# SSD pipeline of a hybrid decoder step: weighted inputs and the scaling of C moved from GpSimd to VectorE

## The chip, the cores and the metric

One core of one Trainium2 chip runs the whole program in one launch. The metric is the device time of that launch in microseconds (us), as a median of runs. In profiles the engines are called PE (TensorE), PEld (its weight loads), DVE (VectorE), ACT (ScalarE), POOL (GpSimd) and SP (SyncE, which here only issues DMAs).

## What is computed

One layer of a decoder trunk for a prompt of 1024 positions and 8 sample sequences: a half-step feed-forward block, a mixing block (sparse attention beside a Mamba-2 SSD branch), and a second half-step feed-forward block. The change lies in the SSD branch alone, whose scan over chunks of 128 positions is, cut to what matters:

```python
def step(h, inp):                                   # one chunk; h is the state of a group
    xc, dtc, Bc, Cc = inp
    acs = jnp.cumsum(dtc * Ar, axis=1)
    decay = jnp.exp(jnp.where(tril, acs[:, :, None] - acs[:, None, :], -jnp.inf))
    xdt = xc * dtc[..., None]
    cb = jnp.einsum('blgn,bsgn->blsg', Cc, Bc)
    y_diag = jnp.einsum('blsg,blsgr,bsgrp->blgrp', cb, decay, xdt)
    y_off = jnp.einsum('blgn,bgrpn,blgr->blgrp', Cc, h, jnp.exp(acs))
    to_end = jnp.exp(acs[:, -1:] - acs)
    h_new = jnp.exp(acs[:, -1])[..., None, None] * h + jnp.einsum('bsgn,bsgr,bsgrp->bgrpn', Bc, to_end, xdt)
    return h_new, y_diag + y_off
```

There are 32 heads of 64 columns in 4 groups (8 heads, 512 columns each), a state of 128 per column, and 8 chunks. The 8 sample sequences each take one step of the same recurrence on a state that is read from and written back to memory.

## The kernel before

The program runs in phases that end with a barrier of all engines. Time steps (`time_steps`, L1416) makes the tables `dt`, `acs`, `te` (which is exp(acs at the chunk's end minus acs)) and `etot` for all chunks and heads. Two phases later `ssd_groups` (L1932) runs the scan as a software pipeline written out by hand: there are N = 4 groups x 8 chunks = 32 steps n, and each engine's program is a plain loop over iterations i that calls small functions on chunk i, i+1 or i+2. The order of each engine's work is the order of these calls, and semaphores tie the engines together.

For chunk n the work is:

- SP loads the chunk's inputs `st` (4 tiles of x, one of B, one of C), the gate `zt`, and `ab`, the row of acs copied to all partitions.
- PE `turn(n)` (L2064) transposes x into the PSUM tile `pX` (one buffer) and B into `pB`, and multiplies B by C into `pB`.
- ACT `copy(n)` takes `pB` to `bt`; ACT `decays(n)` makes `E` (exponentials of the decay, 128 x 8 heads x 128) and `Cs` (exp of acs, the same size, not for the first chunk of a group).
- DVE `enter(n)` (L2234) makes `xdt` = x times dt from `pX` (L2239), then the masked product `cbm` of C and B (L2243).
- POOL `weigh(n)` (L2202) makes `xw` = `xdt` times `te` (L2206), the inputs weighted to the chunk's end; POOL `scale(n)` (L2208) multiplies `Cs` by C in place (L2211).
- DVE `weigh(n)` multiplies `E` by `cbm` (L2268).
- PE `through(n)` (L2074) adds the chunk to the state in `pH` from `xw` and `bt`, then makes the output `pY` from `E` with `xdt` and from `Cs` with the state `hT`.
- DVE `states(n)` adds the faded state to `pH` (`hT`, L2254), `skip(n)` makes y (L2274), `fade(n+1)` makes the faded state `hd` = `hT` times `etot` (L2258), `gate(n)` multiplies y by `zt` (L2263).
- ACT `square`, PE `total`, ACT `roots` and DVE `inverse` and `normalise` make the group norm, once a group.

Beside it run the sample sequences in 32 units m, two iterations late: ACT `decay(m)` scales four states `H` by their decay, DVE `update(m)` adds the input to them (L2284), POOL `read(m)` (L2213) multiplies them by C into `T` (L2218), SP stores them, and one iteration later DVE `reduce(m)` sums `T` (L2291).

In one iteration i DVE calls, in order: `enter(i+2)`, `states(i)`, `weigh(i+1)`, `skip(i)`, `fade(i+1)`, `gate(i)`, `update(i-2)`, `reduce(i-3)`, and in some iterations `inverse` or `normalise`. POOL calls `weigh(i+2)`, `scale(i+1)`, `read(i-2)`. Neither `scale` nor `fade` is called for the first chunk of a group. `xdt` and `xw` have three buffers, `E` and `Cs` two.

Of the kernel before, what the change touches and what calls it, by code (L numbers as in the profile page):

```python
# [12 lines left out]
P = 128  # L13
# [6 lines left out]
TB = SEQ // P  # L20
# [24 lines left out]
ALU = mybir.AluOpType  # L45
# [37 lines left out]
UP = 1  # L83
# [1332 lines left out]
def time_steps(nc, d, o, scr, tok, dt, te, etot, acs, upper, ident, constants):  # L1416
# [3 lines left out]
    with Phase(nc, "ts") as ph:  # L1420
# [9 lines left out]
        negated, turned, moved, stored = (ph.sem(n) for n in ("negated", "turned", "moved", "stored"))  # L1430
        r_in, negabs, exped, logged, ch_s, mm, ex, zero = (ph.sem(n) for n in ("r_in", "negabs", "exped", "logged", "ch", "mm", "ex", "zero"))
# [56 lines left out]
        @block.vector  # L1488
        def _(dve):
            ch = Chain(dve, ch_s)  # L1490
            dve.wait_ge(r_in, UP + 48)
            ch.link(nc.vector.memset(v[:, TB], 0.0))
            ch.link(nc.vector.tensor_tensor(v[:, 0:TB], raw[:, 0:TB], bc(0), ALU.add))
            ch.link(nc.vector.tensor_tensor(v[0:NB, TB], raw[0:NB, TB], rows[0:NB, 0], ALU.add))

            nc.vector.scalar_tensor_tensor(out=e[:], in0=v[:], scalar=-1.0, in1=v[:], op0=ALU.mult, op1=ALU.min).then_inc(negabs, 1)
            dve.wait_ge(exped, UP + 2)
            ch.link(nc.vector.tensor_scalar(u[:], e[:], 1.0, None, ALU.add))
            dve.sem_inc(negabs, 1)
            ch.link(nc.vector.tensor_scalar(r[:], u[:], -1.0, None, ALU.add))  # L1500
            dve.wait_ge(logged, UP + 1)
            ch.link(nc.vector.tensor_scalar(u[:], r[:], 0.0, None, ALU.is_equal))
            ch.link(nc.vector.tensor_tensor(r[:], r[:], u[:], ALU.add))
            ch.link(nc.vector.reciprocal(r[:], r[:]))
            ch.link(nc.vector.tensor_tensor(l[:], l[:], r[:], ALU.mult))
            ch.link(nc.vector.tensor_tensor(l[:], l[:], u[:], ALU.add))
            ch.link(nc.vector.tensor_tensor(l[:], l[:], e[:], ALU.mult))
            ch.link(nc.vector.scalar_tensor_tensor(out=dt[:], in0=v[:], scalar=0.0, in1=l[:], op0=ALU.max, op1=ALU.add))
            ch.link(nc.vector.scalar_tensor_tensor(out=dtA[:, 0:TB], in0=dt[:, 0:TB], scalar=-1.0, in1=bc(1),
                                                   op0=ALU.mult, op1=ALU.mult))  # L1510
            ch.link(nc.vector.scalar_tensor_tensor(out=dtA[:, TB], in0=dt[:, TB], scalar=-1.0, in1=rows[:, 1],
                                                   op0=ALU.mult, op1=ALU.mult))
            dve.wait_ge(zero, UP + 1)
            dve.sem_inc(mm, 1)
            dve.wait_ge(mm, UP + 2)
            f = lambda a: a[:].rearrange("p c h -> p (c h)")
            ch.link(nc.vector.tensor_copy(f(acs), ps[:, 0, 0:TB * SH]))
            dve.sem_inc(negated, 1)
            ch.link(nc.vector.tensor_tensor(f(te), ps[:, 1, 0:TB * SH], f(acs), ALU.subtract))
            dve.sem_inc(ex, 1)  # L1520
            dve.wait_ge(turned, UP + 1)
            nc.vector.tensor_copy(turn[:], pAc).then_inc(moved, 1)
            dve.wait_ge(turned, UP + 2)
            nc.vector.tensor_copy(steps[:], pSt).then_inc(moved, 1)


def dense_pairs():
# [404 lines left out]
def ssd_groups(nc, d, o, scr, h, S, dt, te, etot, acs, upper, dskip, nssd, smc, zsm, ones, ident):  # L1932


    R, PD = SH // SG, DI // SH
    GW, GT = R * PD, 4
    N, UNITS = SG * TB, SG * GT * 2
    RS, RZ, RH, HB = 4, 3, 4, NB // 2
    LAG = 2
    with Phase(nc, "sg") as ph:  # L1940
# [122 lines left out]
        def _(pe):  # L2063
            def turn(n):  # L2064
                q = n % RS
                pe.wait_ge(st_in[q], UP + 16 * (n // RS + 1))
                pe.wait_ge(x_dt, UP + n)
                pe.wait_ge(copied, UP + n)
                for t in range(GT):
                    nc.tensor.transpose(pX[:, t * P:(t + 1) * P], st[:, q, t], ident[:])  # L2070
                nc.tensor.transpose(pB[:, 0:P], st[:, q, GT], ident[:])
                nc.tensor.matmul(pB[:, P:2 * P], st[:, q, GT], st[:, q, GT + 1], start=True, stop=True).then_inc(turned, 1)

            def through(n):  # L2074
                pe.wait_ge(copied, UP + n + 1)
                pe.wait_ge(x_w, UP + n + 1)
                pe.wait_ge(hup, UP + n)
                nc.tensor.matmul(pH[:], bt[:, n % 3, 0:P], xw[:, n % 3], start=True, stop=True).then_inc(h_mm, 1)
                pe.wait_ge(weighed, UP + n + 1)
                pe.wait_ge(c_s, UP + later(n))  # L2080
                pe.wait_ge(skipped, UP + n - 1) if n >= 2 else pe.wait_ge(rows_m, UP + 1)
                first = n % TB == 0
                for t in range(GT):
                    for k in range(1 if first else 2):
                        for x in range(2):
                            r = 2 * t + x
                            lhs, rhs = (xdt[:, n % 3], E[:, n % 2, r]) if k == 0 else (hT[:, (n - 1) % 2], Cs[:, n % 2, r])
                            m = nc.tensor.matmul(pY[PD * x:PD * (x + 1), n % 2, t * P:(t + 1) * P], lhs[:, r * PD:(r + 1) * PD], rhs,
                                                 start=k == 0, stop=first or k == 1)
                            if t == GT - 1 and (first or k == 1):  # L2090
                                m.then_inc(yd[x], 1)
# [107 lines left out]

        @block.gpsimd  # L2200
        def _(pool):
            def weigh(n):  # L2202
                pool.wait_ge(x_dt, UP + n + 1)
                if n >= 3:
                    pool.wait_ge(h_mm, UP + n - 2)
                nc.gpsimd.tensor_tensor(v3(xw[:, n % 3]), v3(xdt[:, n % 3]), wide(te, n), ALU.mult).then_inc(x_w, 1)  # L2206

            def scale(n):  # L2208
                pool.wait_ge(grown, UP + later(n))
                pool.wait_ge(turned, UP + n + 1)  # L2210
                nc.gpsimd.tensor_tensor(Cs[:, n % 2], Cs[:, n % 2], st[:, n % RS, GT + 1].unsqueeze(1).to_broadcast([P, R, P]),  # L2211
                                        ALU.mult).then_inc(c_s, 1)

            def read(m):
                pool.wait_ge(updated, UP + m + 1)
                if m >= 2:
                    pool.wait_ge(reduced, UP + m - 1)
                nc.gpsimd.tensor_tensor(T[:, m % 2], H[:, m % RH], bc[:, m // GT % 2, 1], ALU.mult).then_inc(multd, 1)  # L2218

            weigh(0)  # L2220
            weigh(1)
            for i in range(N + LAG):
                if i + 2 < N:
                    weigh(i + 2)
                if i + 1 < N and (i + 1) % TB:
                    scale(i + 1)
                if 0 <= i - LAG < UNITS:
                    read(i - LAG)

        @block.vector  # L2230
        def _(dve):
            ch = Chain(dve, ch_s)

            def enter(n):  # L2234
                dve.wait_ge(turned, UP + n + 1)
                if n >= 3:
                    wait_y(dve, n - 2)
                    dve.wait_ge(x_w, UP + n - 2)
                nc.vector.tensor_tensor(v3(xdt[:, n % 3]), v3(pX[:]), wide(dt, n), ALU.mult).then_inc(x_dt, 1)  # L2239
                if n >= 2:  # L2240
                    dve.wait_ge(weighed, UP + n - 1)
                dve.wait_ge(copied, UP + n + 1)
                nc.vector.tensor_tensor(cbm[:, n % 2], bt[:, n % 3, P:2 * P], upper[:], ALU.mult).then_inc(cb_m, 1)  # L2243

            def states(n):
                dve.wait_ge(h_mm, UP + n + 1)
                dve.wait_ge(h_d, UP + later(n))
                wait_y(dve, n)
                if n % TB == 1 and n > TB:
                    dve.wait_ge(ssm_saved, UP + 16 * (n // TB))  # L2250
                if n % TB == 0:
                    nc.vector.tensor_copy(hT[:, n % 2], pH[:]).then_inc(hup, 1)
                else:
                    nc.vector.tensor_tensor(hT[:, n % 2], hd[:, n % 2], pH[:], ALU.add).then_inc(hup, 1)  # L2254

            def fade(n):
                dve.wait_ge(hup, UP + n)
# [7 lines left out]
            def weigh(n):  # L2265
                dve.wait_ge(exped, UP + n + 1)
                dve.wait_ge(cb_m, UP + n + 1)
                nc.vector.tensor_tensor(E[:, n % 2], E[:, n % 2], cbm[:, n % 2].unsqueeze(1).to_broadcast([P, R, P]), ALU.mult).then_inc(weighed, 1)  # L2268
# [50 lines left out]
            for i in range(N + LAG + 1):  # L2319
# [3 lines left out]
                    states(i)  # L2323
                if i + 1 < N:
                    weigh(i + 1)
                if i < N:
                    skip(i)
                if i + 1 < N and (i + 1) % TB:
# [673 lines left out]
```

## Time and profile before

| what | value |
|---|---|
| median of 3 runs | 4206.62 us (4206.62 to 4208.69) |
| the profiled execution, its own time | 4201.92 us |
| its span in the profile | 4200.1 us |
| PE busy over the span | 3763.9 us (90%) |
| DVE busy over the span | 1980.0 us (47%) |
| ACT busy over the span | 922.1 us (22%) |
| POOL busy over the span | 357.5 us (9%) |
| `ssd_groups` in the span | 2097 to 2400 us |
| PE, DVE, ACT, POOL busy in 2097 to 2400 | 212.3, 273.3, 214.7, 165.5 us |

The busy shares of the whole span mix phases that have different limits: PE leads in the feed-forward and projection phases, DVE in `ssd_groups`, which is 7% of the span. A phase is judged by its own window. A recorded instruction's time runs from its start to its end, waits for a port or an operand included, and neighbouring instructions of DVE overlap by some tens of ns, so the distance from one start to the next is what an instruction takes of an engine that never stops.

### The profile page before, as it was taken

Reading aid. Unit: us, or ns where it says so; the run is one execution under the profiler, and the core shown is the slowest. Engines: PE = TensorE matmul, PEld = TensorE weight load, DVE = VectorE, ACT = ScalarE, POOL = GpSimd, SP = SyncE. Lnnn points to the kernel's source line nnn. Section 1 sums busy time; section 2 is a strip of 40 time slices with the busy share of each in tenths; the row PEclk is TensorE's granted clock in tenths of the full one; section 3 lists DMA queues with packets and bytes.
Section 4 is the critical chain, followed back from the end, with each engine's and each line's share of the span. In section 5 each row is a group of like instructions: output and inputs, shape, how many; then the busy total and the mean of one; then the engine's idle time right before and its main releaser. Section 6 shows DMA issues by size and latency. Waiting matters only on the chain. (4 is left out here: it accounts for less than half of the span.)

```text
span 4200.1 us, 47795 instructions
## 1 busy us (share of the span) xinstructions
PE 3763.9 (90%) x17940; PEld 2933.7 (70%) x17940; DVE 1980.0 (47%) x4316; ACT 922.1 (22%) x1992; POOL 357.5 (9%) x372
## 2 busy tenths in 40 slices
PE   5999999987986799999867589789898799999996
PEld 3888888874652688888755456445565588888885
DVE  3444444441003888864379832245531344444444
ACT  2111111112003122222277500056300211111111
POOL 0000000000000000000056411254000000000000
PEclk8999999998987899999968689899989899999998
DMA  4333333215133222222267432200222122222221
GB/s 183 121 121 121 121 121 121 110 71 222 35 107 59 78 90 67 98 81 97 70 215 219 137 105 76 72 16 11 69 62 81 40 91 81 91 85 86 91 81 70
DMA packets 170788, 406.30 MB, mean 97 GB/s; under 512 B 25720, under 2 KB 102728, under 8 KB 148792
## 3 DMA queue, kind: packets, MB, share of 16 engines
q1 hardware_dynamic: 156712, 355.20, 25.1%
q10 hardware_dynamic: 10656, 27.07, 1.8%
q0 software_dynamic: 3200, 21.11, 1.4%
q8 instruction: 137, 2.24, 0.2%
q14 instruction: 83, 0.68, 0.1%
HBM read 335.35 MB, written 68.14 MB: 96 GB/s over the span
## 5 line engine op out<-in xcount | busy, mean ns | idle before, releaser
L572 ACT ACTIVATE f_u<-f_Y 128x258 f32<-128x258 f32 x408 | 157.3, 386 | 1101.1 <-PE f_Y L510 1101.1
L653 DVE TENSOR_TENSOR f_g<-f_u,f_Z 128x258 f32<-128x258 f32 x136 | 57.6, 423 | 390.8 <-PE f_Z L510 390.8
L737 PE MATMUL pja_ps<-h,pja_w 128*128 128x344 f32 x720 | 211.2, 457 | 27.4 <-DMA pja_w<-in_w_att 27.4
L737 PEld LDWEIGHTS pja_ps<-h,pja_w 128*128 128x128 f32 x720 | 138.2, 192 | 100.4 <-issue 30.1
L510 PE MATMUL f_Y<-h,raw 128*128 128x258 f32 x704 | 173.0, 390 | 33.6 <-PEq L111 33.6
L623 DVE TENSOR_TENSOR f_g<-f_u,f_X 128x258 f32<-128x258 f32 x136 | 57.6, 423 | 295.0 <-PE f_X L510 294.8
L510 PEld LDWEIGHTS f_Y<-h,raw 128*128 128x128 f32 x704 | 134.3, 193 | 61.6 <-issue 42.6
L510 PE MATMUL f_X<-h,raw 128*128 128x258 f32 x704 | 168.8, 383 | 0.0
L510 PE MATMUL f_Y<-f_tc,f_sums 128*128 128x258 f32 x704 | 167.5, 380 | 1.2 <-DVE f_sums L394 1.2
L510 PE MATMUL f_Y<-f_tc,raw 128*128 128x258 f32 x704 | 167.7, 380 | 0.9 <-ACT f_u L572 0.9
L510 PE MATMUL f_Y<-h,f_sums 128*128 128x258 f32 x704 | 167.6, 381 | 1.0 <-ACT f_u L572 1.0
L510 PE MATMUL f_Z<-h,f_sums 128*128 128x258 f32 x704 | 167.6, 380 | 0.1
L510 PE MATMUL f_Z<-f_tc,f_sums 128*128 128x258 f32 x704 | 167.5, 380 | 0.0
L1739 ACT ACTIVATE S<-dn_Y 128x258 f32<-128x258 f32 x168 | 64.4, 383 | 410.0 <-PE dn_Y L1679 410.0
L510 PEld LDWEIGHTS f_X<-h,raw 128*128 128x128 f32 x704 | 135.0, 192 | 20.0
L510 PEld LDWEIGHTS f_Y<-h,f_sums 128*128 128x128 f32 x704 | 133.1, 189 | 21.5 <-ACT f_u L572 1.8
L510 PEld LDWEIGHTS f_Y<-f_tc,f_sums 128*128 128x128 f32 x704 | 132.8, 189 | 22.0 <-issue 2.0
L510 PEld LDWEIGHTS f_Y<-f_tc,raw 128*128 128x128 f32 x704 | 133.1, 189 | 21.5 <-ACT f_u L572 1.8
L510 PEld LDWEIGHTS f_Z<-h,f_sums 128*128 128x128 f32 x704 | 133.1, 189 | 20.4 <-DVE f_g L632 0.6
L510 PEld LDWEIGHTS f_Z<-f_tc,f_sums 128*128 128x128 f32 x704 | 133.3, 189 | 19.8
L737 PE MATMUL mo_ps<-h,mo_w 128*128 128x344 f32 x384 | 113.9, 460 | 17.5 <-DMA mo_w<-in_w_out 17.5
L1163 PE MATMUL att_pS<-kT,att_qb 64*128 64x512 f32 (+3 forms) x384 | 92.0, 529 | 36.9 <-DMA att_qb<-scr_qk 23.9
(436 smaller groups left out, 7505.5 us busy)
## 6 DMA issues: line engine op xcount, KB each, us to landing
raw<-in_w_f1i SPq DMA_DIRECT2D x44, 1024.0 KB, 4.8
raw<-in_w_f2i SPq DMA_DIRECT2D x44, 1024.0 KB, 4.8
f_wa<-in_w_ada SPq DMA_DIRECT2D x14, 2048.0 KB, 9.8
dn_raw<-in_w_dense SPq DMA_DIRECT2D x28, 1024.0 KB, 5.9
raw<-in_w_f1o SPq DMA_DIRECT2D x16, 1024.0 KB, 4.7
sg_ab<-scr_acs SPq DMA_DIRECT2D x32, 512.0 KB, 5.3
raw<-in_w_f2o SPq DMA_DIRECT2D x16, 1024.0 KB, 4.8
scr_xc<-dn_cv SPq DMA_DIRECT2D x24, 512.0 KB, 4.0
```

The lines of the kernel that those rows point to most:

```text
L510: m = nc.tensor.matmul(bank[i % 2][:, 0:SUB], left[:, k], column(i, which, k), start=fresh and k == 0, stop=k == kp - 1, skip_group_check= ...
L572: nc.scalar.activation(u[:, i % 2, n], bank[i % 2][:, 0:SUB], ACT.Copy).then_inc(done, 1)
L623: nc.vector.tensor_tensor(g[:, i % 2, 0], u[:, i % 2, 0], X[i % 2][:, 0:SUB], ALU.add).then_inc(xread, 1)
L653: nc.vector.tensor_tensor(g[:, i % 2, 1], u[:, i % 2, 1], Z[i % 2][:, 0:SUB], ALU.add).then_inc(zread, 1)
L737: m = nc.tensor.matmul(ps[q][:, c, 0:NC], slots[:, q, k], rhs[:, k, c * NC:(c + 1) * NC], start=k == 0, stop=k == kt - 1)
L1163: v = nc.tensor.matmul(pS[:, x, c:e], qb[64 * x:64 * x + 64, b % 2, 4 * m + 2 * gp + p], kT[64 * x:64 * x + 64, m, c:e], start=True, stop= ...
L1739: nc.scalar.activation(u[:, i % 2, n], Y[i % 2][:, 0:SUB], ACT.Copy).then_inc(done, 1)
```

## The change

`te` is multiplied by `dt` once, in `time_steps`, so that `xw` can be made from `pX` directly, beside `xdt`, on DVE (`enter`). `scale` goes from POOL's program to DVE's, behind `weigh`. PE's `turn(n)` waits for `xw` instead of `xdt` before it overwrites `pX`, `through` waits for both, and `enter` waits for `h_mm` (the use of the old `xw`) where it waited for `xw`. POOL keeps `read` alone.

```diff
@@ time_steps, DVE
             nc.vector.tensor_copy(steps[:], pSt).then_inc(moved, 1)
+            dve.wait_ge(exped, UP + 5)
+            ch.link(nc.vector.tensor_tensor(te[:], te[:], dt[:, 0:TB], ALU.mult))
@@ ssd_groups, PE
             def turn(n):
                 q = n % RS
                 pe.wait_ge(st_in[q], UP + 16 * (n // RS + 1))
-                pe.wait_ge(x_dt, UP + n)
+                pe.wait_ge(x_w, UP + n)
                 pe.wait_ge(copied, UP + n)
             def through(n):
                 pe.wait_ge(copied, UP + n + 1)
                 pe.wait_ge(x_w, UP + n + 1)
+                pe.wait_ge(x_dt, UP + n + 1)
                 pe.wait_ge(hup, UP + n)
@@ ssd_groups, POOL
-            def weigh(n):
-                pool.wait_ge(x_dt, UP + n + 1)
-                if n >= 3:
-                    pool.wait_ge(h_mm, UP + n - 2)
-                nc.gpsimd.tensor_tensor(v3(xw[:, n % 3]), v3(xdt[:, n % 3]), wide(te, n), ALU.mult).then_inc(x_w, 1)
-
-            def scale(n):
-                pool.wait_ge(grown, UP + later(n))
-                pool.wait_ge(turned, UP + n + 1)
-                nc.gpsimd.tensor_tensor(Cs[:, n % 2], Cs[:, n % 2], st[:, n % RS, GT + 1].unsqueeze(1).to_broadcast([P, R, P]),
-                                        ALU.mult).then_inc(c_s, 1)
-
-            weigh(0)
-            weigh(1)
             for i in range(N + LAG):
-                if i + 2 < N:
-                    weigh(i + 2)
-                if i + 1 < N and (i + 1) % TB:
-                    scale(i + 1)
                 if 0 <= i - LAG < UNITS:
                     read(i - LAG)
@@ ssd_groups, DVE
                 if n >= 3:
                     wait_y(dve, n - 2)
-                    dve.wait_ge(x_w, UP + n - 2)
+                    dve.wait_ge(h_mm, UP + n - 2)
                 nc.vector.tensor_tensor(v3(xdt[:, n % 3]), v3(pX[:]), wide(dt, n), ALU.mult).then_inc(x_dt, 1)
+                nc.vector.tensor_tensor(v3(xw[:, n % 3]), v3(pX[:]), wide(te, n), ALU.mult).then_inc(x_w, 1)
+            def scale(n):
+                dve.wait_ge(grown, UP + later(n))
+                nc.vector.tensor_tensor(Cs[:, n % 2], Cs[:, n % 2], st[:, n % RS, GT + 1].unsqueeze(1).to_broadcast([P, R, P]),
+                                        ALU.mult).then_inc(c_s, 1)
                 if i + 1 < N:
                     weigh(i + 1)
+                    if (i + 1) % TB:
+                        scale(i + 1)
                 if i < N:
                     skip(i)
```

DVE's order in one regular iteration of `ssd_groups`, from the update of one sample unit to the update of the next, before:

```order
L2284 SCALAR_TENSOR_TENSOR sg_H<-sg_bc,sg_xd,sg_H 128x128 x4
L2291 TENSOR_REDUCE sg_ys<-sg_T 128x4
L2239 TENSOR_TENSOR sg_xdt<-sg_pX,dt 128x512
L2243 TENSOR_TENSOR sg_cbm<-sg_bt,upper 128x128
L2254 TENSOR_TENSOR sg_hT<-sg_hd,sg_pH 128x512
L2268 TENSOR_TENSOR sg_E<-sg_E,sg_cbm 128x1024
L2274 SCALAR_TENSOR_TENSOR h<-sg_st,dskip,sg_pY 128x128 x4
L2258 TENSOR_TENSOR sg_hd<-sg_hT,etot 128x512
L2263 TENSOR_TENSOR h<-h,sg_zt 128x4x128
```

The same stretch of DVE's program after the change (line numbers are those of the changed kernel):

```order
L2275 SCALAR_TENSOR_TENSOR sg_H<-sg_bc,sg_xd,sg_H 128x128 x4
L2282 TENSOR_REDUCE sg_ys<-sg_T 128x4
L2224 TENSOR_TENSOR sg_xdt<-sg_pX,dt 128x512
L2225 TENSOR_TENSOR sg_xw<-sg_pX,te 128x512
L2229 TENSOR_TENSOR sg_cbm<-sg_bt,upper 128x128
L2240 TENSOR_TENSOR sg_hT<-sg_hd,sg_pH 128x512
L2259 TENSOR_TENSOR sg_E<-sg_E,sg_cbm 128x1024
L2244 TENSOR_TENSOR sg_Cs<-sg_Cs,sg_st 128x1024
L2265 SCALAR_TENSOR_TENSOR h<-sg_st,dskip,sg_pY 128x128 x4
L2249 TENSOR_TENSOR sg_hd<-sg_hT,etot 128x512
L2254 TENSOR_TENSOR h<-h,sg_zt 128x4x128
```

Two rows are new: `xw` stands between `xdt` and `cbm`, and the product with `Cs` stands between `E` and y.

POOL's order over two regular iterations of `ssd_groups` before:

```order
L2218 TENSOR_TENSOR sg_T<-sg_H,sg_bc 128x512
L2206 TENSOR_TENSOR sg_xw<-sg_xdt,te 128x512
L2211 TENSOR_TENSOR sg_Cs<-sg_Cs,sg_st 128x1024
L2218 TENSOR_TENSOR sg_T<-sg_H,sg_bc 128x512
L2206 TENSOR_TENSOR sg_xw<-sg_xdt,te 128x512
L2211 TENSOR_TENSOR sg_Cs<-sg_Cs,sg_st 128x1024
```

After the change the whole phase on POOL is one row:

```order
L2209 TENSOR_TENSOR sg_T<-sg_H,sg_bc 128x512 x32
```

Only the 32 products of the sample states are left there.

## Rows read from the trace of the kernel before

**Rows 1.** Windows: stretch, length, busy us (instructions) by engine, PE clock, DMA share, GB/s.

```profile
2097.00:2397.00 300.00, 209.97 (x1601) 165.77 (x1602) 272.12 (x533) 214.67 (x523) 165.45 (x92) 0.74 0.64 201
2150.00:2224.00 74.00, 57.26 (x455) 45.01 (x457) 73.97 (x146) 63.68 (x154) 49.60 (x27) 0.79 0.74 232
```

**Rows 2.** Waits, 2100 to 2400 us: total us, times, longest.

```profile
PEld sg_pY L2088 <- issue: 67.0, 29, 3.3
```

**Rows 3.** Timeline of DVE, one regular iteration: start us, length us, line, operation.

```profile
2192.94 0.67 DVE L2239 TENSOR_TENSOR sg_xdt<-sg_pX,dt 128x512 f32<-128x512 f32 x1
2193.54 0.38 DVE L2243 TENSOR_TENSOR sg_cbm<-sg_bt,upper 128x128 f32<-128x128 f32 x1
2193.85 0.68 DVE L2254 TENSOR_TENSOR sg_hT<-sg_hd,sg_pH 128x512 f32<-128x512 f32 x1
2194.44 1.46 DVE L2268 TENSOR_TENSOR sg_E<-sg_E,sg_cbm 128x1024 f32<-128x1024 f32 x1
2195.83 1.11 DVE L2274 SCALAR_TENSOR_TENSOR h<-sg_st,dskip,sg_pY 128x128 f32<-128x128 f32 x4
2196.86 1.81 DVE L2258 TENSOR_TENSOR sg_hd<-sg_hT,etot 128x512 f32<-128x512 f32 x1
2198.59 0.68 DVE L2263 TENSOR_TENSOR h<-h,sg_zt 128x512 f32<-128x512 f32 x1
2199.20 1.13 DVE L2284 SCALAR_TENSOR_TENSOR sg_H<-sg_bc,sg_xd,sg_H 128x128 f32<-128x128 f32 x4
2200.25 0.67 DVE L2291 TENSOR_REDUCE sg_ys<-sg_T 128x4 f32<-128x512 f32 x1
2200.84 0.67 DVE L2239 TENSOR_TENSOR sg_xdt<-sg_pX,dt 128x512 f32<-128x512 f32 x1
```

**Rows 4.** Timeline of POOL, the same iteration.

```profile
2193.73 1.09 POOL L2206 TENSOR_TENSOR sg_xw<-sg_xdt,te 128x512 f32<-128x512 f32 x1
2194.79 3.33 POOL L2211 TENSOR_TENSOR sg_Cs<-sg_Cs,sg_st 128x1024 f32<-128x1024 f32 x1
2200.40 1.27 POOL L2218 TENSOR_TENSOR sg_T<-sg_H,sg_bc 128x512 f32<-128x512 f32 x1 [2.28 <-DVE sg_H L2284]
```

**Rows 5.** Timelines of POOL and DVE, the ramp and the iteration at 2133 us.

```profile
2115.35 2.09 DVE L2268 TENSOR_TENSOR sg_E<-sg_E,sg_cbm 128x1024 f32<-128x1024 f32 x1
...
2132.93 2.36 POOL L2211 TENSOR_TENSOR sg_Cs<-sg_Cs,sg_st 128x1024 f32<-128x1024 f32 x1 [6.95 <-ACT sg_Cs L2169]
...
2133.22 2.21 DVE L2243 TENSOR_TENSOR sg_cbm<-sg_bt,upper 128x128 f32<-128x128 f32 x1 [8.37 <-ACT sg_bt L2141]
...
2135.95 1.21 DVE L2268 TENSOR_TENSOR sg_E<-sg_E,sg_cbm 128x1024 f32<-128x1024 f32 x1
2137.09 1.11 DVE L2274 SCALAR_TENSOR_TENSOR h<-sg_st,dskip,sg_pY 128x128 f32<-128x128 f32 x4
2138.12 0.68 DVE L2258 TENSOR_TENSOR sg_hd<-sg_hT,etot 128x512 f32<-128x512 f32 x1
2138.72 0.68 DVE L2263 TENSOR_TENSOR h<-h,sg_zt 128x512 f32<-128x512 f32 x1
2139.33 0.68 DVE L2239 TENSOR_TENSOR sg_xdt<-sg_pX,dt 128x512 f32<-128x512 f32 x1
2139.93 0.28 DVE L2243 TENSOR_TENSOR sg_cbm<-sg_bt,upper 128x128 f32<-128x128 f32 x1
```

**Rows 6.** Groups by line, 2100 to 2400 us: count, busy us, mean ns, idle before.

```profile
L2258 DVE TENSOR_TENSOR sg_hd<-sg_hT,etot 128x512 f32<-128x512 f32 x28 | 49.4, 1766 | 0.0
L2268 DVE TENSOR_TENSOR sg_E<-sg_E,sg_cbm 128x1024 f32<-128x1024 f32 x32 | 47.2, 1476 | 0.0
L2243 DVE TENSOR_TENSOR sg_cbm<-sg_bt,upper 128x128 f32<-128x128 f32 x32 | 13.1, 408 | 17.8 <-ACT sg_bt L2141 17.8
```

**Rows 7.** Timeline at the end of time steps.

```profile
1377.27 0.40 ACT L1466 ACTIVATE te<-te 128x256 f32<-128x256 f32 x1
...
1381.53 0.83 SPq L1627 DMA_DIRECT2D dn_raw<-in_w_dense  x2
```

## Prediction

> **What bounds the kernel now.** The change touches one phase, so I read that phase's window first, and not the shares of the whole span. From 2097 to 2397 us DVE is busy for 272.1 of 300 us, ACT for 214.7, PE for 210.0 and POOL for 165.5; in a stretch without the ramp, 2150 to 2224, DVE is busy for 73.97 of 74.00 us [rows 1]. An engine that never rests in a pipeline sets its pace. The list of waits says the same from the other side: PE's weight loads wait 67.0 us ahead of `pY`, held in PE's queue where it waits for the products that `pY` reads [rows 2]. DVE's own line of `cbm` shows 17.8 us of idle time, in two waits for ACT in the ramp [rows 6]; they are no part of the steady pace.
>
> Next I read one iteration of DVE: nine groups, start to start, from 2192.94 to 2200.84, 7.90 us without a gap [rows 3]. What the reader is to see is that three of them are longer than the same instruction elsewhere. `hd` takes 1.81 us, and `gate`, with as many elements, also both inputs in SBUF, 0.68. `E` takes 1.46 and `cbm` 0.38. In the iteration at 2133 us `hd` takes 0.68, `E` 1.21, and the next `cbm` 0.28 [rows 5]. The difference is POOL: in the regular iteration its `xw` runs from 2193.73 to 2194.82, its `Cs` from 2194.79 to 2198.12 [rows 4]; in the other one its `Cs` had ended at 2135.29, before `E` began [rows 5]. In the regular one each waits for the other: `E` starts under `xw` and is 0.25 longer, `Cs` starts under `E` and takes 3.33 instead of 2.36, `hd` starts at 2196.86 under `Cs` and ends 0.55 after it. So part of DVE's busy time is waiting for POOL, and it is that part that the change gives back.
>
> **What it adds to DVE.** The price is the distance from one start to the next, since neighbours overlap. `xw`: 512 elements from `pX` with a table of SBUF, like `xdt`, which takes 0.60 (2192.94 to 2193.54) [rows 3]. It is made 32 times; the first four fall before DVE's wait of 8.37 us for ACT [rows 5], which swallows them. 28 x 0.60 = 16.8 us. `Cs`: 1024 elements, both inputs in SBUF, one of them repeated over the heads, just like `E`, which without POOL takes 1.14 (2135.95 to 2137.09) [rows 5]. 28 products, the first swallowed by the same wait: 27 x 1.14 = 30.8 us. Sum added: 47.6 us.
>
> **What it gives back.** By the groups of the phase [rows 6], each counted at the length it has beside an idle POOL. `hd`: 49.4 - 28 x 0.68 = 30.4, of which 1.1 lies ahead of the wait: 29.3. `E`: 47.2 - 32 x 1.21 = 8.5, of which 1.1 lies ahead of it (the first `E`, 2.09 [rows 5], has 0.88 of it, the second the 0.25 of a regular one): 7.4. `cbm`: 13.1 - 32 x 0.28 = 4.1, all of it at the wait or behind. Sum: 40.8 us. Net: 47.6 - 40.8 = **6.8 us more**.
>
> One iteration as a check: 7.90 + 0.60 + 1.14 - 1.13 (`hd`, 1.73 to 0.60) - 0.25 (`E`) - 0.10 (`cbm`) = 8.16 us [rows 3, 5]. 0.26 more, times 28 iterations, is 7.3; the iteration at 2133 us is shorter by 0.8, since its `cbm` loses 1.93 and `Cs` adds 1.14. That leaves 6.5, the same within rounding.
>
> POOL's remaining product `T` gives nothing back and takes nothing: it starts when the update ends (2200.40) and lasts 1.27 [rows 4], until 2201.67. Beside it DVE runs the reduction and `xdt`, with one SBUF input each; before, `cbm` came 1.2 us behind the update and met its end (0.38); now `xw` stands between, and `cbm` comes at 1.8.
>
> **What the new order makes wait.** `turn(n)` now waits for `xw` instead of `xdt`, 0.60 later; it is needed one iteration later, and PE has 67.0 us of waiting in hand in the phase, 29 waits of some 2.3 us [rows 2]. Behind it in PE's queue stand `pH` and `pY`. `pY` waits for `Cs`, which ended at 2198.12, 3.68 us behind the start of `E` at 2194.44 [rows 3, 4]; on DVE it ends 1.14 + 1.21 = 2.35 behind it. So `pY`, for which ACT's next `E` and DVE's `skip` wait, comes earlier. DVE's `scale` waits for ACT's exponentials; ACT makes those of a chunk an iteration ahead and is busy for 63.7 of 74 us [rows 1], 6.8 per iteration of 7.9, and would have 8.16. SP frees `st` behind `skip` and `scale`, both within the iteration as before. In the ramp the added work lies in front of the 8.37 us wait, which ends on a load.
>
> The product of `te` and `dt`: 256 elements, once. ACT's last exponential ends at 1377.67, and the next phase's first load is issued at 1381.53 [rows 7], behind stores of the same phase; this product is over long before. Nothing.
>
> **The sum.** The profiled execution took 4201.92 us, its span 4200.1; with 6.8 more it would take 4208.7. The runs' median is 4206.62, 4.7 above the profiled one; on it the same sum gives **4213 us**, 0.16% more. A measurement of this kernel tells from no change about 0.2%, 8.4 us. So the forecast is no difference that can be told, on the slow side.
>
> **Bounds of what is not shown.** No row shows either new product in its place. `Cs`: at least `E`'s 1.14, at most 1.39, `E`'s pitch beside POOL [rows 3], if anything still meets it: 27 x 0.25 = 6.8 more. I take 1.14, as POOL is idle then. `xw`: 0.60, or at most its full 0.67: 28 x 0.07 = 2.0. `hd` and `E` can't fall under 0.60 and 1.14, so no row offers more than 40.8 back, and below only the runs' scatter is left (the profiled one lies 4.7 under the median).
>
> `xdt` reads PSUM and goes to the next start in 0.60, `gate` reads SBUF alone and takes 0.61 (2198.59 to 2199.20) [rows 3]: reading PSUM costs nothing extra here. The Trainium skill (Perfetto Trace Analysis, section Optimizing Scalar/DVE Operations) has it otherwise: some 60 ns of access overhead for DVE on SBUF and 125 on PSUM. By it `xw` would cost 65 ns more than an operation on SBUF, an estimate of 1.8 us in all, and the sum would be 8.6.
>
> **Rivals.**
>
> 1. *The new products cost their full lengths* (slower). If the overlap of neighbours is lost, as between `skip` and an operation that needs its result, `Cs` costs 1.21 and `xw` 0.67: 27 x 0.07 + 28 x 0.07 = 3.9 more, net 10.7, 4217 us. It decides from 0.03 us per new product on, since 1.6 us are missing to the bound. Against it: all rows of DVE overlap by 0.06 to 0.09 where the next one does not read the last. 0.22.
>
> 2. *`T` meets a product of DVE* (slower). If `T` came 0.8 us later than it does, `cbm` and then `E` would wait for it, 0.25 an iteration as now: net 13.8, 4220 us. Against it: `T` has no work in front of it on POOL any more. 0.07.
>
> 3. *Nothing is given back* (slower). Then `hd` keeps 1.8 us for a reason of its own: 4206.6 + 47.6 = 4254 us. Against it stands the one `hd` of 0.68 [rows 5]. The Trainium skill, in the same section, advises to offload work from a saturated DVE, even to GPSIMD, and adds that this may not help since the two share a read port; this change goes the other way, and the row of `hd` speaks for the addition. 0.03.
>
> 4. *The pace is not DVE's* (faster). If the path over `Cs` to `pY` and back sets it, it becomes 1.3 us shorter (3.68 to 2.35), and the iteration falls towards ACT's 6.8 us: up to 28 x 1.1 = 31 less, 4176 us. Against it: DVE has no gap in 74 us, and its instructions in order add up to 8.16. 0.04.
>
> **How the numbers follow.** The forecast has 0.64. Within 0.2%: 0.64. Slower: rivals 1 to 3, 0.32. Faster: rival 4, 0.04. The range takes in the forecast with the scatter of the runs downward (4213 less 4.7 and a little rounding, 4207, and 2 more for a fast set of runs) and rivals 1 and 2 upward: 4205 to 4221; rivals 3 and 4 are left out.
>
> **What would show it.** Right: `hd` at 0.68 throughout, `E` at 1.21, `cbm` at 0.28; two new groups on DVE of 32 x 0.68 and 28 x 1.21; no gap on DVE; a regular iteration of 8.16 us; the phase some 7 us longer and all others as they were; POOL at 41 us in the phase. Wrong: gaps on DVE ahead of `enter` or `scale`; `E` or `Cs` above 1.3 us under `T`; an iteration under 7.9.

## The result, and the profile after

The changed kernel takes 4214.89 us (median of 10 runs, 4210.99 to 4222.05), the kernel before 4207.33 us (10 runs, 4201.14 to 4213.17): a ratio of 1.002, 95% interval 1.0011 to 1.003, 7.6 us more. The forecast was 4213 us: 6.8 us more than the 4206.62 us known then.

The same two windows of the changed kernel as in [rows 1]:

```profile
2097.00:2397.00 300.00, 198.63 (x1546) 150.51 (x1547) 265.76 (x555) 211.11 (x511) 36.98 (x30) 0.78 0.65 202
2150.00:2224.00 74.00, 54.36 (x461) 41.27 (x458) 73.97 (x156) 63.63 (x160) 11.41 (x9) 0.86 0.75 230
```

DVE is as full as before, 73.97 of 74.00 us, and POOL fell from 49.6 to 11.4. (The first window cuts the phase elsewhere, since it begins later in this execution.) DVE's timeline over one regular iteration of the changed kernel, which answers to [rows 3]:

```profile
2205.21 0.68 DVE L2224 TENSOR_TENSOR sg_xdt<-sg_pX,dt 128x512 f32<-128x512 f32 x1
2205.81 0.68 DVE L2225 TENSOR_TENSOR sg_xw<-sg_pX,te 128x512 f32<-128x512 f32 x1
2206.40 0.28 DVE L2229 TENSOR_TENSOR sg_cbm<-sg_bt,upper 128x128 f32<-128x128 f32 x1
2206.60 0.68 DVE L2240 TENSOR_TENSOR sg_hT<-sg_hd,sg_pH 128x512 f32<-128x512 f32 x1
2207.20 1.22 DVE L2259 TENSOR_TENSOR sg_E<-sg_E,sg_cbm 128x1024 f32<-128x1024 f32 x1
2208.34 1.22 DVE L2244 TENSOR_TENSOR sg_Cs<-sg_Cs,sg_st 128x1024 f32<-128x1024 f32 x1
2209.47 1.11 DVE L2265 SCALAR_TENSOR_TENSOR h<-sg_st,dskip,sg_pY 128x128 f32<-128x128 f32 x4
2210.51 0.68 DVE L2249 TENSOR_TENSOR sg_hd<-sg_hT,etot 128x512 f32<-128x512 f32 x1
2211.11 0.68 DVE L2254 TENSOR_TENSOR h<-h,sg_zt 128x512 f32<-128x512 f32 x1
2211.71 1.13 DVE L2275 SCALAR_TENSOR_TENSOR sg_H<-sg_bc,sg_xd,sg_H 128x128 f32<-128x128 f32 x4
2212.76 0.67 DVE L2282 TENSOR_REDUCE sg_ys<-sg_T 128x4 f32<-128x512 f32 x1
2213.36 0.67 DVE L2224 TENSOR_TENSOR sg_xdt<-sg_pX,dt 128x512 f32<-128x512 f32 x1
```

Eleven groups where there were nine, 8.15 us from `xdt` to `xdt` where it was 7.90, still without a gap. `E`, `hd` and `cbm` have the lengths that they had beside an idle POOL [rows 5]. The groups of DVE in the phase, which answer to [rows 6], with the two new ones:

```profile
L2259 DVE TENSOR_TENSOR sg_E<-sg_E,sg_cbm 128x1024 f32<-128x1024 f32 x32 | 38.9, 1216 | 0.0
...
L2244 DVE TENSOR_TENSOR sg_Cs<-sg_Cs,sg_st 128x1024 f32<-128x1024 f32 x28 | 34.0, 1213 | 0.0
...
L2225 DVE TENSOR_TENSOR sg_xw<-sg_pX,te 128x512 f32<-128x512 f32 x32 | 21.6, 676 | 0.0
...
L2249 DVE TENSOR_TENSOR sg_hd<-sg_hT,etot 128x512 f32<-128x512 f32 x28 | 19.0, 679 | 0.0
...
L2229 DVE TENSOR_TENSOR sg_cbm<-sg_bt,upper 128x128 f32<-128x128 f32 x32 | 9.0, 281 | 16.2 <-ACT sg_bt L2144 16.2
```

`hd` fell from 49.4 to 19.0 us, `E` from 47.2 to 38.9, `cbm` from 13.1 to 9.0: 42.8 us off, 55.6 on.

How long the phase is, is read from DVE's first instruction in it and the start of its last normalising product. By instructions of `sg_eps` and of `sg_pD`, the kernel before and then the changed one:

```profile
L2309 DVE MEMSET sg_eps<- x1: 59/59/59, 2097.6 to 2097.6; 128x1 f32 x1
...
L2306 DVE SCALAR_TENSOR_TENSOR S<-S,nssd,sg_pD x8: 1264/1272/1281, 2377.6 to 2402.4; 128x1024 f32<-128x1024 f32 x8
```

```profile
L2300 DVE MEMSET sg_eps<- x1: 59/59/59, 2109.3 to 2109.3; 128x1 f32 x1
...
L2297 DVE SCALAR_TENSOR_TENSOR S<-S,nssd,sg_pD x8: 1266/1272/1279, 2396.1 to 2420.9; 128x1024 f32<-128x1024 f32 x8
```

304.8 us before, 311.6 after: **6.8 us more**. The whole spans differ by 19.2 us (4200.1 and 4219.3), 11.7 of them ahead of the phase. That is scatter, not the new product of `te` and `dt`: in the experiments below the phase began between 2102.1 and 2106.0 us where that product is left out (e2, e3, e6), and between 2098.4 and 2111.5 us where it is in. So single profiles are compared here by the phase, and kernels by the ratio of many runs; whether the other phases stayed exactly as they were can't be told from them. The phase scatters a little too: its ramp, up to the end of DVE's second wait for `bt`, takes 35.6 us in both kernels above and up to 37.5 us in the experiments, so a difference of less than 2 us between two phases is not read as one.

### The profile page after: what moved, and what is told of

Its sections match the earlier page's. It is cut to its first block and busy times, and to the rows that moved or that the text cites. A ratio compares the mean times of both kernels' runs of the same rounds, so it can differ in the third digit from the quotient of the medians.

```text
span 4219.3 us, 47772 instructions
## 1 busy us (share of the span) xinstructions
PE 3768.0 (89%) x17940; PEld 2927.9 (69%) x17940; DVE 1988.7 (47%) x4377; ACT 921.6 (22%) x1992; POOL 232.5 (6%) x312
## 5 line engine op out<-in xcount | busy, mean ns | idle before, releaser
L623 DVE TENSOR_TENSOR f_g<-f_u,f_X 128x258 f32<-128x258 f32 x136 | 57.6, 423 | 292.7 <-PE f_X L510 292.5
L2489 PE MATMUL gg_ps<-h,gg_w 128*128 128x344 f32 x384 | 118.0, 461 | 7.9 <-DMA gg_w<-in_w_so 7.9
```

The lines of the kernel that those rows point to most:

```text
L623: nc.vector.tensor_tensor(g[:, i % 2, 0], u[:, i % 2, 0], X[i % 2][:, 0:SUB], ALU.add).then_inc(xread, 1)
L2489: m = nc.tensor.matmul(ps[n % BANKS][:, 0:NC], w[:, t % 2, k], rhs(k, c), start=k == 0, stop=k == KD - 1)
```

## The experiments

The theory to be tested: DVE sets the pace of the phase, and its instructions with two SBUF inputs never run beside one of POOL that reads SBUF; the one that comes later waits for the other's end. The change then trades 47.6 us of new work for 40.8 us of such waits. Rivals: the lengths are the instructions' own, or another engine's chain sets the pace. The median of the kernel before was 4207.78 us beside e1 to e4 (23 runs) and 4207.99 beside e5 to e8 (17 runs).

| kernel | us | ratio to before, 95% interval | phase, us |
|---|---|---|---|
| before | 4207.3 | 1 | 304.8 |
| the change | 4214.9 | 1.0011 to 1.003 | 311.6 |
| e1, xw alone on DVE | 4231.0 | 1.004 to 1.0065 | 324.0 |
| e2, Cs alone on DVE | 4209.9 | 0.9993 to 1.0011 | 306.4 |
| e3, neither product | 4179.1 | 0.9914 to 0.9941 | 272.4 |
| e4, xw on DVE, Cs on POOL, new order | 4200.4 | 0.9971 to 0.9988 | 292.7 |
| e5, e4 with the inverse moved | 4195.8 | 0.996 to 0.9983 | 290.6 |
| e6, xw from SBUF | 4222.1 | 1.0026 to 1.0054 | 316.0 |
| e7, a spare reading product on POOL | 4243.8 | 1.0071 to 1.0101 | 339.1 |
| e8, a spare memset on POOL | 4216.0 | 1.001 to 1.0029 | 312.4 |

**e1, half of the change.** From the changed kernel, `scale` goes back to POOL:

```diff
-                    if (i + 1) % TB:            # DVE
-                        scale(i + 1)
+                if i + 1 < N and (i + 1) % TB:  # POOL, ahead of read(i - LAG)
+                    scale(i + 1)
```

> Half of the change: xw on VectorE from PSUM, the scaling of C left on GpSimd, where it now follows the sample product T without xw in between. Theory (an instruction of VectorE with both inputs in SBUF and one of GpSimd never run side by side; whichever starts first finishes): the scaling starts right behind T, some 1.3 us behind the update's end, and takes 2.36; cbm comes 1.8 us behind the update and waits for it, so cbm grows from 0.28 to about 2.0 us while hd falls to 0.68 and E to 1.21. An iteration of about 8.7 us, the phase some 20 us longer than before: 4227 us. Rival (the parts add up as in the sum of the prediction: xw costs 16.8, E and cbm give back 11.5, hd keeps 1.8): 4213 us, hd still 1.8.

Measured: 4230.98 us, the phase 19.2 longer than before. POOL's and DVE's timelines of e1:

```profile
2179.60 1.28 POOL L2215 TENSOR_TENSOR sg_T<-sg_H,sg_bc 128x512 f32<-128x512 f32 x1 [5.25 <-DVE sg_H L2278]
2180.82 2.36 POOL L2208 TENSOR_TENSOR sg_Cs<-sg_Cs,sg_st 128x1024 f32<-128x1024 f32 x1
```

```profile
2180.03 0.68 DVE L2232 TENSOR_TENSOR sg_xdt<-sg_pX,dt 128x512 f32<-128x512 f32 x1
2180.63 0.68 DVE L2233 TENSOR_TENSOR sg_xw<-sg_pX,te 128x512 f32<-128x512 f32 x1
2181.23 2.10 DVE L2237 TENSOR_TENSOR sg_cbm<-sg_bt,upper 128x128 f32<-128x128 f32 x1
2183.26 0.68 DVE L2248 TENSOR_TENSOR sg_hT<-sg_hd,sg_pH 128x512 f32<-128x512 f32 x1
```

`cbm`, 0.28 us of work, takes 2.10: it begins 0.4 behind the start of `Cs` of POOL and ends 0.15 behind its end, while `xdt` and `xw`, which read PSUM and one SBUF input, run beside `T` unharmed. In this iteration `cbm` waits 1.82 us, where `hd` waited 1.13 before. The groups of the whole phase, the last one being the diagonal products of `inverse`:

```profile
L2237 DVE TENSOR_TENSOR sg_cbm<-sg_bt,upper 128x128 f32<-128x128 f32 x32 | 42.3, 1322 | 18.4 <-ACT sg_bt L2144 18.4
L2262 DVE TENSOR_TENSOR sg_E<-sg_E,sg_cbm 128x1024 f32<-128x1024 f32 x32 | 40.4, 1263 | 0.0
L2252 DVE TENSOR_TENSOR sg_hd<-sg_hT,etot 128x512 f32<-128x512 f32 x28 | 20.1, 718 | 0.0
L2294 DVE TENSOR_SCALAR sg_diag<-ident,sg_root 128x128 f32<-128x128 f32 x32 | 14.2, 513 | 0.1
```

Against [rows 6], `hd` and `E` are 36.1 us shorter, `cbm` and the diagonal products (7.8 us before) 35.6 longer. So the waits for POOL only moved, and the 16.8 us of `xw` came on top. The rival's sum by parts (4213) fell: what a wait costs hangs on which instruction meets which, not only on how much POOL has to do.

**e2, the other half.** From the kernel before, `scale` alone goes to DVE, as in the change.

> The other half: the scaling of C on VectorE, xw left on GpSimd from xdt. Theory: 27 x 1.14 = 30.8 us more, hd falls to 0.68 and gives back 29.3; xw still starts ahead of E, so E stays at 1.46. An iteration of about 7.9 us, 4208 us, no difference to before that can be told. Rival (hd's length is its own): hd stays 1.8, 4238 us.

Measured: 4209.88 us, the phase 1.6 longer; `hd` has fallen to 0.68 us and `E` has stayed, as expected:

```profile
L2265 DVE TENSOR_TENSOR sg_E<-sg_E,sg_cbm 128x1024 f32<-128x1024 f32 x32 | 47.1, 1470 | 0.0
L2255 DVE TENSOR_TENSOR sg_hd<-sg_hT,etot 128x512 f32<-128x512 f32 x28 | 19.0, 678 | 0.0
```

Moving `Cs` alone is a plain exchange.

**e3, without POOL's two products.** The state is updated from `xdt` without the weights `te`, and `Cs` is not multiplied by C:

```diff
-                nc.gpsimd.tensor_tensor(v3(xw[:, n % 3]), v3(xdt[:, n % 3]), wide(te, n), ALU.mult).then_inc(x_w, 1)
+                pool.sem_inc(x_w, 1)
-                nc.gpsimd.tensor_tensor(Cs[:, n % 2], ...
-                                        ALU.mult).then_inc(c_s, 1)
+                pool.sem_inc(c_s, 1)
-                nc.tensor.matmul(pH[:], bt[:, n % 3, 0:P], xw[:, n % 3], start=True, stop=True).then_inc(h_mm, 1)
+                nc.tensor.matmul(pH[:], bt[:, n % 3, 0:P], xdt[:, n % 3], start=True, stop=True).then_inc(h_mm, 1)
```

> The kernel before without GpSimd's two products: the state is updated from xdt without its weights, and Cs is not multiplied by C; GpSimd only signals in their place. Theory: VectorE's own work is 6.42 us an iteration once it waits for nothing; ScalarE's chain of some 6.9 us may then set the pace. hd 0.68, E 1.21, cbm 0.28; 28 to 41 us less, 4166 to 4179 us. The change then adds 47.6 us to this. Rival (VectorE does not wait for GpSimd, its instructions are that long): 4207 us.

Measured: 4179.05 us, the phase 32.4 shorter, though DVE does exactly the same instructions as before. The stretch of e3 that answers to the second of [rows 1], and DVE's waits for `bt` behind the ramp, from 2140 to 2365 us:

```profile
2150.00:2224.00 74.00, 58.32 (x488) 44.53 (x489) 69.69 (x164) 70.58 (x178) 13.42 (x11) 0.84 0.84 263
```

```profile
DVE sg_cbm L2242 <- ACT sg_bt L2141: 4.6, 4, 2.5
```

ACT is now a little fuller than DVE, and DVE waits 4.6 us for its copy `bt`; neither the kernel before nor the changed one has such a wait behind the ramp. So at least 32 us of DVE's busy time were waits for POOL, and ACT is a second limit close behind. In the changed kernel DVE is still the limit, so this doesn't touch it.

**e4, a version for both engines.** From e1, POOL's `scale(n)` waits for `weighed` instead of `turned`, and DVE calls `weigh(i+1)`, `states(i)`, `skip(i)`, `reduce(i-3)`, `fade(i+1)`, `gate(i)`, `update(i-2)`, so that three instructions with at most one SBUF input stand behind `E`:

```diff
+                if i + 1 < N:
+                    weigh(i + 1)
                 if i < N:
                     states(i)
-                if i + 1 < N:
-                    weigh(i + 1)
-                if i < N:
                     skip(i)
+                if 0 <= i - LAG - 1 < UNITS:
+                    reduce(i - LAG - 1)
...
-                if 0 <= i - LAG - 1 < UNITS:
-                    reduce(i - LAG - 1)
```

> xw on VectorE from PSUM; the scaling of C on GpSimd, but it starts only when E is weighed; VectorE's order is changed so that instructions with at most one SBUF input stand behind E: hT, y and the sum of the sample product, 2.2 us, then hd. Theory: the scaling runs beside those; hd waits some 0.1 us, an iteration is about 7.25 us, 28 x 0.65 = 18 us less than before: 4189 us. Rival (TensorE's or ScalarE's chain sets the pace once VectorE is shorter, or the scaling lies too late for pY): no better than before, 4205 us or more, with gaps on VectorE.

Measured: 4200.44 us, the phase 12.1 shorter than before. DVE's timeline of e4 from `E` on, and POOL's:

```profile
2200.12 1.21 DVE L2262 TENSOR_TENSOR sg_E<-sg_E,sg_cbm 128x1024 f32<-128x1024 f32 x1
2201.26 0.68 DVE L2248 TENSOR_TENSOR sg_hT<-sg_hd,sg_pH 128x512 f32<-128x512 f32 x1
2201.86 1.11 DVE L2268 SCALAR_TENSOR_TENSOR h<-sg_st,dskip,sg_pY 128x128 f32<-128x128 f32 x4
2202.89 0.67 DVE L2285 TENSOR_REDUCE sg_ys<-sg_T 128x4 f32<-128x512 f32 x1
2203.49 0.90 DVE L2252 TENSOR_TENSOR sg_hd<-sg_hT,etot 128x512 f32<-128x512 f32 x1
...
2207.47 1.21 DVE L2262 TENSOR_TENSOR sg_E<-sg_E,sg_cbm 128x1024 f32<-128x1024 f32 x1
```

```profile
2201.48 2.36 POOL L2208 TENSOR_TENSOR sg_Cs<-sg_Cs,sg_st 128x1024 f32<-128x1024 f32 x1 [1.43 <-DVE sg_E L2262]
```

`Cs` is back at 2.36 us, the time it took beside a waiting DVE [rows 5], three DVE instructions run beside it at full speed, and `hd` waits 0.22. An iteration is 7.35 us. The direction was right, the size was missed: of the 18 us expected, 12.1 came in the phase and 7.3 between the medians. I had counted every iteration at 0.65. The regular ones gained 0.55; one at a group's end, which has no `Cs` to win on, lost 0.24 (6.51 where it was 6.27); and the diagonal products of the inverse met `T` (9.6 us in all where they took 7.8). The rival fell: DVE has no gap in these iterations.

**e5, the inverse moved.** From e4, `inverse(g)` is called ahead of `update`.

> The reordered kernel (e4) with the inverse root and its eight diagonal products ahead of the update instead of behind it, so that GpSimd's sample product T no longer runs beside them. Theory: in e4 the eight products took 2.65 us where T ran beside them, 2.06 before and 1.66 with GpSimd idle; three times 0.6 to 1.0 us, 2 to 3 us less than e4: 4198 us, the phase some 2 us shorter. Rival (ScalarE's roots come too late for the earlier place): a gap ahead of the inverse, no gain.

Measured: 4195.78 us, the phase 2.1 shorter than in e4, 2.7 behind the ramp. The diagonal products of e4 and then of e5, with the shortest, the middle and the longest in ns:

```profile
L2294 DVE TENSOR_SCALAR sg_diag<-ident,sg_root x32: 273/275/1282, 2220.9 to 2385.2; 128x128 f32<-128x128 f32 x32
...
L2294 DVE TENSOR_SCALAR sg_diag<-ident,sg_root x32: 274/281/288, 2218.6 to 2381.3; 128x128 f32<-128x128 f32 x32
```

None is above 0.29 us any more, where the longest in e4 took 1.28. By the phase the theory holds; the medians differ by more, but the intervals of the two ratios overlap. **e5 beats both kernels**: 0.9972 of before, 0.996 to 0.9983.

**e6, the source of xw.** In the changed kernel, `xw` is made from `xdt` in SBUF, and `te` is left as it was:

```diff
-                nc.vector.tensor_tensor(v3(xw[:, n % 3]), v3(pX[:]), wide(te, n), ALU.mult).then_inc(x_w, 1)
+                dve.wait_ge(x_dt, UP + n + 1)
+                nc.vector.tensor_tensor(v3(xw[:, n % 3]), v3(xdt[:, n % 3]), wide(te, n), ALU.mult).then_inc(x_w, 1)
```

> The changed kernel, but VectorE makes xw from xdt in SBUF (as GpSimd did) instead of from PSUM, and te is not multiplied by dt. Theory: reading PSUM costs VectorE nothing extra, while xw now has to wait for the end of xdt and has two SBUF inputs beside the end of T: 0.1 to 0.2 us more for each of 28, 3 to 6 us more than the change: 4218 to 4221 us. Rival (a PSUM source is dearer by 65 ns, as a page of the Trainium skill has it): 2 us less than the change, 4213 us.

Measured: 4222.05 us, the phase 4.4 longer than the change's. DVE's timeline of e6:

```profile
2203.61 0.68 DVE L2222 TENSOR_TENSOR sg_xdt<-sg_pX,dt 128x512 f32<-128x512 f32 x1
2204.32 0.69 DVE L2224 TENSOR_TENSOR sg_xw<-sg_xdt,te 128x512 f32<-128x512 f32 x1
2204.93 0.28 DVE L2228 TENSOR_TENSOR sg_cbm<-sg_bt,upper 128x128 f32<-128x128 f32 x1
```

From `xdt` to `xw` it is 0.71 us instead of 0.60, and `xw` itself is no shorter (0.69, and 0.61 to the next start). So the PSUM source saves 0.11 an iteration, by needing nothing that was just written; in 28 iterations that is 3.1 of the 4.4 us. One `xw` that begins while `T` runs takes 1.26 us. The rival's 2 us less didn't show.

**e7 and e8, what excludes what.** In the changed kernel, POOL gets one spare instruction in each of 28 iterations, let go by the end of y, ahead of `read`. Its output is not used, and no other engine waits for it:

```diff
+            def spare(n):
+                pool.wait_ge(skipped, UP + n)
+                pool.wait_ge(c_j, UP + later(n) - 1)
+                nc.gpsimd.tensor_tensor(junk[:], upper[:].unsqueeze(1).to_broadcast([P, GT, P]), ident[:].unsqueeze(1).to_broadcast([P, GT, P]), ALU.mult).then_inc(c_j, 1)
```

In e8 the product is `nc.gpsimd.memset(junk[:], 0.0)`.

> The changed kernel with 28 products of two SBUF constants (128 x 512, alone some 1.27 us) added on GpSimd, each let go by the end of y, so beside hd, gate and the update on VectorE; its output is not used. Theory (instructions with two SBUF inputs on VectorE and a reading one on GpSimd never run side by side): VectorE loses up to 1.2 us an iteration in hd, gate or the update, up to 32 us, 4225 to 4247 us; or GpSimd's product gets its turn late and is stretched past 2 us with VectorE unharmed. Rival (they share and both slow by a little): hd, gate and update each some 10% longer, no instruction by 0.5 us or more.

> The same as e7 with GpSimd only writing: a memset of 128 x 512 in place of the product. Theory (it is GpSimd's reading that excludes VectorE's second SBUF input): hd 0.68, gate 0.68, the updates as in the changed kernel, 4215 us. Rival (any work of GpSimd excludes it): one of them longer by the memset's length, 0.4 us or more, 11 us in all.

Measured: e7 4243.81 us, the phase 27.5 longer than the change's; e8 4216.02 us, the phase 0.8 longer. Timelines of POOL and DVE in e7, then in e8:

```profile
2201.46 2.26 POOL L2210 TENSOR_TENSOR sg_junk<-upper,ident 128x512 f32<-128x512 f32 x1 [4.62 <-DVE h L2274]
...
2201.29 0.68 DVE L2258 TENSOR_TENSOR sg_hd<-sg_hT,etot 128x512 f32<-128x512 f32 x1
2201.90 0.68 DVE L2263 TENSOR_TENSOR h<-h,sg_zt 128x512 f32<-128x512 f32 x1
2202.50 2.15 DVE L2284 SCALAR_TENSOR_TENSOR sg_H<-sg_bc,sg_xd,sg_H 128x128 f32<-128x128 f32 x4
```

```profile
2197.06 0.53 POOL L2210 MEMSET sg_junk<- 128x512 f32 x1 [4.60 <-DVE h L2274]
...
2196.91 0.68 DVE L2258 TENSOR_TENSOR sg_hd<-sg_hT,etot 128x512 f32<-128x512 f32 x1
2197.51 0.68 DVE L2263 TENSOR_TENSOR h<-h,sg_zt 128x512 f32<-128x512 f32 x1
2198.12 1.14 DVE L2284 SCALAR_TENSOR_TENSOR sg_H<-sg_bc,sg_xd,sg_H 128x128 f32<-128x128 f32 x4
```

POOL's product comes while `hd` runs. `hd` and `gate` keep their 0.68 us, and the update takes 2.15 instead of 1.13. The product itself takes 2.26 us, where the equally large `T` takes 1.27, and ends 1.2 us behind the start of the update: so it waited through `hd` and `gate` and then held up the update. The memset at the same place leaves `hd`, `gate` and the update as they were, and the 0.8 us of the phase are within the scatter of the ramp. It is whole instructions that wait, not two that slow each other a little. Such a wait is inside the recorded length of an instruction. A wait for an operand is not, other than the text ahead of the prediction has it: the 8.37 us that `cbm` waits for `bt` [rows 5] stand as idle time, beside its 2.21.

## Why the prediction was right

- *DVE sets the pace.* Shown: DVE has no wait behind the ramp before or after the change until the last group's norm, and the phase grows and shrinks with DVE's instructions and their waits for POOL, but for e3, where ACT comes in.
- *What it adds.* `xw` takes 0.60 to 0.59 from start to start, `Cs` 1.13 to 1.14: the taken values. Rival 1 (full lengths) fell by these rows, though the runs' median, 4214.9, lies between it and the forecast.
- *What it gives back.* `hd` 0.679, `E` 1.216, `cbm` 0.281 us on the mean, against 0.68, 1.21 and 0.28. Net 6.8 us by the phase, as summed, and also behind the ramp alone (269.2 us became 275.9). By the runs' medians it is 7.6, with an interval of 4.6 to 12.6 us, so only the phase tells the sum this closely. Rivals 3 and 4 fell with it.
- *What the new order makes wait.* Nothing on DVE. PE's wait ahead of `pY` fell from 67.0 [rows 2] to 48.3 us, but its waits for the load of `st` ahead of `pX`, of which the prediction expected no change, rose from 10.2 to 26.1 (the lines stand below). PE had the time, and DVE waits for none of it. `T` still met the first `cbm` with a unit ahead of it, where no reduction stands between (0.38 us, once), and the diagonal products of three inverses, which the prediction doesn't speak of and which take 7.8 us with the last one in both kernels. Rival 2 didn't come.
- *The mechanism* is told by e3 (DVE's own work is shorter than its records), e7 and e8 (by whom it is held up). The Trainium skill (SBUF — State Buffer, section Who interferes with whom) states it: a VectorE instruction with two SBUF inputs contends with a GpSimd instruction that reads SBUF, not with one that only writes it, and the ports that the two share are an exclusive lock. The trace agrees: 1.02 us lost in e7, none in e8. The same section has it that issue order decides who blocks; in e7, by the recorded starts, it did not, since `gate` began 0.44 us behind the waiting product and still ran ahead of it.
- *The weighed rule.* That DVE's access to PSUM costs more than to SBUF (the Trainium skill, Perfetto Trace Analysis, section Optimizing Scalar/DVE Operations) does not show in these instructions: `xw` takes 0.68 us from PSUM and 0.69 from SBUF, 0.60 and 0.61 from start to start (e6).

PE's waits of the changed kernel ahead of `pY` and for `st`:

```profile
PEld sg_pY L2091 <- issue: 48.3, 31, 2.0
PEld sg_pX L2072 <- DMA sg_st<-scr_xc: 26.1, 13, 3.5
```

On which side of 0.2% a measurement falls was a matter of chance at this size: the interval, 0.11 to 0.3%, has that bound inside it. It does not reach down to no difference, so with ten runs a side the change can be told to be slower, which the prediction had not expected of a measurement.

## What to carry to other kernels

Where two engines hold each other up as VectorE and GpSimd do here, the busy time of the fuller one holds waits for the other: compare each instruction with the same form where the other engine rests, and count only the difference as what an unloading gives back. Moving work to the full engine then costs its price less those waits, here 47.6 us less 40.8. What gained here was to place the other engine's work beside instructions that don't meet it: e4 and e5, with `Cs` still on GpSimd, are 7 and 12 us under the kernel before. So look at the order before moving work. Both have `xw` on VectorE; what the order alone would win, with `xw` left on GpSimd too, was not run.

## What the runs showed that I had not expected

- Half of the change costs more than the whole: with `xw` alone moved, `Cs` of POOL slid under a small product of 0.28 us and made it take 2.10 us (e1), 19.2 us in the phase. The prediction's sum by parts would not have shown it; the expectation of e1 did.
- A waiting GpSimd product does not get its turn between two such VectorE instructions that follow each other closely: in e7 it waited through `hd` and `gate` (1.0 us) and ran only where the update began, in front of it. The expectation of e7 had left open which of the three would meet it.
- Runs of the same kernel spread over more than the effect: 12 us in the ten of the kernel before (4201.14 to 4213.17), 16.5 in the ten of e8. With ten runs a side the 0.2% could still be told from nothing.
